# Down projection of the feed-forward as seven products of block sums in place of eight

## The diff under test

The feed-forward has a stage of its own and goes in quarters of 1024 inner units, with four up tiles each. In a quarter the activations u (512 tokens by 1024) and the down weights (1024 by 1024) are cut into 2 by 2 blocks, and the product is made as seven products of blocks, each of 256 tokens by 512 inner units by 512 columns (Winograd's form of Strassen's algorithm), in place of eight. A product takes 24 matmuls of 512 columns: two blocks of 128 tokens, four of 128 inner units, three parts. Three of the products, X1, Z and Y2, use a block of weights as loaded; Y1, X2, X3 and X4 use the sums t1 to t4. GpSimd makes t1, t3 and t4, VectorE makes t2. X1, Z and X4 use plain blocks of activations; the other four use four combinations, which VectorE makes in place in u and which are split like all else. Sums of products that go to two places of x are kept in v, and GpSimd adds v to x or takes it from x. So seven tiles of down weights are split a quarter in place of four. The factor of the norm is spread over all partitions by four small matmuls, and is put on when VectorE takes the output of up from PSUM with the relu; ScalarE squares it, and the additions to x are plain. The twelve idle matmuls at the end of the stage are kept.

```diff
-                if idle is not None:
-
-                    unread = max(j for j in range(len(outs)) if bank[j] == 0)
-                    pe.wait_ge(s.evac_v, done_v[unread])
-                    for _ in range(IDLE_PASSES):
-                        pe.matmul(ps[:, 0, :], idle[:, 0:P], idle, start=True, stop=True)
...
-        def relu2(j):
-
-            def a(e, p, st):
-                if st.k >= 4:
-
-                    e.wait_ge(st.s.evac_v, st.done_v[st.k - 4])
-                st.chain.link(e.activation(tmp[:, st.k % 4, :], p, ACT.Relu))
-                return e.activation(u.hi[:, j, :], tmp[:, st.k % 4, :], ACT.Square)
-
-            def v(e, p, st):
-                t = tmp[:, st.k % 4, :]
-                st.chain.link(e.tensor_tensor(t, t, t, ALU.mult))
-                return e.tensor_tensor(u.lo[:, j, :], t, u.hi[:, j, :].bitcast(F32), ALU.subtract)
-            return dict(a=a, v=v)
...
-        up_tiles = [[tile(t.kc, t.n, t.load, lambda w, n=n: [fm(w, h, 128 * j, P, range(DC), **relu2(2 * n + j)) for j in range(2)])
-                     for n, t in enumerate(up_of(I, l, m))] for m in range(2)]
-        ups, downs = half // P, 8 * half // 512
-        down_tiles = [residual_tiles(I["w_down"][l], u, half // P, weighted(x, inv), m * half, lambda q, m=m: m * (ups + downs) + 4 * q + 3) for m in range(2)]
-        tiles = up_tiles[0] + down_tiles[0] + up_tiles[1] + down_tiles[1]
-        ends = 2 * (ups + downs)
-        tail = rms_beside(C, ring, x, lambda c, i: tmp[:, i, :] if c == 0 else norm_rows_of(ring)[:, i, 0:512], ends - downs // 2 - 4, ends - 4)
-        lead = rms_flips(C, C.gains[2 * l + 1], h, ring)
-        lead.update(src=lambda i, j: x[:, i, j * P:(j + 1) * P])
-        gemm(nc, "mlp", ps, ring, tiles, RING, nxt, lead, side=mean_squares_beside(x, junk, sums, mean, inv, tail), idle=u.hi[:, 0, :])
+        feed_forward(nc, ctx, ps, ring, C, x, I["w_up"][l], I["w_down"][l], C.gains[2 * l + 1], nxt)
...
+QUARTERS, HOMES, IN_TURN = 4, 3, 11
+X1, Z, Y1, X2, Y2, X3, X4 = range(4, 11)
+BANKS = {X1: 0, Z: 2, Y1: 4, X2: 0, Y2: 2, X3: 4, X4: 0}
...
+    h = pair(nc, ctx, "h2", [P, DC, T])
+    a11, a_2, mix = pair(nc, ctx, "a11", [P, 4, 256]), pair(nc, ctx, "a_2", [P, 4, T]), pair(nc, ctx, "a_mix", [P, 4, 4, 256])
+    u, w = sb("u", [P, DC, T]), pair(nc, ctx, "mlp_w", [P, HOMES, SLOT])
+    v = sb("mlp_v", [P, 2, 512])
...
+            def product(m, n, have):
+                pe.wait_ge(s.split, splits(m, n))
+                pe.wait_ge(s.a_lo, 16 * m + have)
+                for i in range(2):
+                    if n == X1:
+                        pe.wait_ge(s.taken, outs(m - 1, X4, i) if m else outs(0, 0, i))
+                    else:
+                        pe.wait_ge(s.taken, outs(m, {Z: 1, Y1: 2, X2: X1, Y2: Z, X3: Y1, X4: X2}[n], i))
+                    if n == X2:
+                        pe.wait_ge(s.copied, 2 * m + i + 1)
+                    for k in range(4):
+                        for q, (lhsT, rhs) in enumerate(products(activations(n, k, i), home(m, n, k, 512))):
+                            mm = pe.matmul(ps[:, BANKS[n] + i, :], lhsT, rhs, start=(k == 0 and q == 0), stop=(k == 3 and q == 2))
+                    mm.then_inc(s.out_done, 1)
...
+            for m in range(QUARTERS):
+                up(m, 0)
+                up(m, 1)
+                if m == 0:
+                    pe.wait_ge(s.ones, 1)
+                    for i in range(TT):
+                        pe.wait_ge(s.diag, i + 1)
+                        pe.matmul(ps[:, 7, i * P:(i + 1) * P], ones[:, :], diag[:, i, :], start=True, stop=True).then_inc(s.spread, 1)
+                up(m, 2)
+                up(m, 3)
+                product(m, X1, 4)
+                product(m, Z, 12)
+                product(m, Y1, 13)
+                product(m, X2, 14)
+                product(m, Y2, 15)
+                product(m, X3, 16)
+                product(m, X4, 12)
...
+            def hi(m, n):
+                src, slot = source(m, n)
+                if n < X1:
+                    act.wait_ge(ready[slot], 16 * (2 * m + 1))
+                elif n in (X1, Z, Y2):
+                    act.wait_ge(ready[slot], 16 * (2 * m + 2))
+                elif n == Y1:
+                    act.wait_ge(s.t1, m + 1)
+                elif n == X2:
+                    act.wait_ge(s.t2, m + 1)
+                elif n == X3:
+                    act.wait_ge(s.t3, m + 1)
+                else:
+                    act.wait_ge(s.t4, m + 1)
+                if number(m, n) >= HOMES:
+                    act.wait_ge(s.out_done, 2 * (number(m, n) - HOMES + 1))
+                act.activation(w.hi[:, number(m, n) % HOMES, :], src, ACT.Copy).then_inc(s.hi_done, 1)
...
+            for m in range(QUARTERS):
+                if m:
+                    hi(m, 2)
+                square(m, 0)
+                plain_hi(m, 0)
+                square(m, 1)
+                if m:
+                    hi(m, 3)
+                plain_hi(m, 1)
+                square(m, 2)
+                plain_hi(m, 2)
+                square(m, 3)
+                hi(m, X1)
+                plain_hi(m, 3)
+                square(m, 4)
+                plain_hi(m, 4)
+                square(m, 5)
+                plain_hi(m, 5)
+                hi(m, Z)
+                for which in (S1, S2, S4, S3):
+                    mixed_hi(m, 0, which)
+                square(m, 6)
+                plain_hi(m, 6)
+                square(m, 7)
+                plain_hi(m, 7)
+                hi(m, Y1)
+                mixed_hi(m, 1, S1)
+                copy(m)
+                hi(m, X2)
+                mixed_hi(m, 1, S2)
+                mixed_hi(m, 1, S4)
+                mixed_hi(m, 1, S3)
+                hi(m, Y2)
+                hi(m, X3)
+                hi(m, X4)
+                if m + 1 < QUARTERS:
+                    hi(m + 1, 0)
+                    hi(m + 1, 1)
...
+            def first_mix(m, half):
+                k1, k2 = slice(2 * half, 2 * half + 2), slice(4 + 2 * half, 6 + 2 * half)
+                dve.wait_ge(s.a_lo, 16 * m + (12 if half else 6))
+                dve.tensor_tensor(u[:, k2, 256:512], u[:, k1, 256:512], u[:, k2, 256:512], ALU.subtract).then_inc(s.combined, 1)
+            def other_mixes(m, half):
+                k1, k2 = slice(2 * half, 2 * half + 2), slice(4 + 2 * half, 6 + 2 * half)
+                n = 8 * m + 4 * half
+                dve.wait_ge(s.combined, n + 1)
+                dve.tensor_tensor(u[:, k1, 256:512], u[:, k1, 0:256], u[:, k1, 256:512], ALU.subtract).then_inc(s.combined, 1)
+                dve.wait_ge(s.combined, n + 2)
+                dve.tensor_tensor(u[:, k1, 0:256], u[:, k2, 256:512], u[:, k1, 0:256], ALU.subtract).then_inc(s.combined, 1)
+                dve.wait_ge(s.combined, n + 3)
+                dve.tensor_tensor(u[:, k2, 0:256], u[:, k2, 0:256], u[:, k1, 0:256], ALU.add).then_inc(s.combined, 1)
...
+            def sum_up(m, n):
+                for i in range(2):
+                    dve.wait_ge(s.out_done, outs(m, n, i))
+                    if n == X2:
+                        dve.wait_ge(s.taken, outs(m, X1, i))
+                    else:
+                        dve.wait_ge(s.added, 6 * m + i + 1)
+                    dve.tensor_tensor(v[:, i, :], v[:, i, :], ps[:, BANKS[n] + i, :], ALU.add).then_inc(s.taken, 1)
+            def second_sum(m):
+                dve.wait_ge(s.split, splits(m, Y1))
+                a, b, c, d = (ring.slots[:, n, :] for n in slots(m))
+                dve.tensor_tensor(a, c, a, ALU.add).then_inc(s.t2, 1)
...
+            for m in range(QUARTERS):
+                if m:
+                    lo(m, 2)
+                take(m, 0)
+                plain_lo(m, 0)
+                take(m, 1)
+                if m:
+                    lo(m, 3)
+                plain_lo(m, 1)
+                take(m, 2)
+                plain_lo(m, 2)
+                take(m, 3)
+                lo(m, X1)
+                plain_lo(m, 3)
+                take(m, 4)
+                plain_lo(m, 4)
+                take(m, 5)
+                plain_lo(m, 5)
+                lo(m, Z)
+                first_mix(m, 0)
+                other_mixes(m, 0)
+                for which in (S1, S2, S4, S3):
+                    mixed_lo(m, 0, which)
+                take(m, 6)
+                plain_lo(m, 6)
+                take(m, 7)
+                plain_lo(m, 7)
+                first_mix(m, 1)
+                lo(m, Y1)
+                mixed_lo(m, 1, S1)
+                second_sum(m)
+                other_mixes(m, 1)
+                lo(m, X2)
+                mixed_lo(m, 1, S2)
+                for i in range(2):
+                    dve.wait_ge(s.copied, 2 * m + i + 1)
+                    dve.tensor_tensor(x[:, i, 0:512], x[:, i, 0:512], v[:, i, :], ALU.add).then_inc(s.taken, 1)
+                mixed_lo(m, 1, S4)
+                mixed_lo(m, 1, S3)
+                drains(m, Z, 0, 0)
```

(84 more changed lines are left out.)

214 lines of the change are left out of this document (added).

## The computation

```python
D_MODEL, SEQ, DEPTH, D_FF = 1024, 512, 2, 4096

def hybrid_layer(x, ...):
    ...
    x = x + mixed @ w_out
    h = rmsnorm(x, norm_mlp)
    return x + jnp.square(jax.nn.relu(h @ w_up)) @ w_down
```

## The kernel as it stood

| what | value |
|---|---|
| time, median of 3 runs | 3350.31 us (3350.21 to 3354.08) |
| profiled execution | 3350.45 us |
| its span | 3348.7 us |
| PE busy | 3167.4 us, 95% |
| VectorE (DVE) busy | 1283.1 us, 38% |
| ScalarE (ACT) busy | 948.0 us, 28% |
| GpSimd (POOL) busy | 237.3 us, 7% |
| mean granted TensorE clock | 0.98 |

### One profiled run, no edit

How to read it: one execution, slowest core, us unless ns; L and a number is a source line. 1 busy time by engine, 2 the same in 40 slices (tenths; PEclk the granted TensorE clock), 3 DMA queues, 4 the chain that set the end, 5 groups by cost and what they waited for, 6 DMA issues and landing times. The chain is left out here.

```text
span 3348.7 us, 39948 instructions
## 1 busy us (share of the span) xinstructions
PE 3167.4 (95%) x16118; PEld 2168.7 (65%) x16118; DVE 1283.1 (38%) x1761; ACT 948.0 (28%) x1543; POOL 237.3 (7%) x363
## 2 busy tenths in 40 slices
PE   6999999999999999999997999999998899999996
PEld 5886688888787568888885476444436557544442
DVE  3425554342522554334356472111116656111113
ACT  3225424132422633323342421000004542000001
POOL 1004200000100410000000200000000320000000
PEclk9999999999999999999997999999998999999999
DMA  6320123321541022332311236999992214799997
GB/s 160 114 63 26 64 88 101 101 88 63 134 136 38 1 88 88 101 99 91 95 32 23 89 138 267 421 422 422 422 412 67 65 52 176 310 421 422 422 422 303
DMA packets 234303, 590.23 MB, mean 176 GB/s; under 512 B 42966, under 2 KB 146332, under 8 KB 185004
## 3 DMA queue, kind: packets, MB, share of 16 engines
q1 hardware_dynamic: 234156, 588.16, 46.9%
HBM read 581.82 MB, written 2.10 MB: 174 GB/s over the span
## 5 line engine op out<-in xcount | busy, mean ns | idle before, releaser
L2624 PE MATMUL ps<-w_ring,xe 128*64 128x512 f32 x1024 | 232.6, 599 | 27.2 <-DMA w_ring<-in_w 22.1
L2624 PE MATMUL ps<-ex_front,xe 128*64 128x512 f32 x1024 | 232.9, 598 | 0.0
L2624 PE MATMUL ps<-ex_front,hidT 128*64 128x512 f32 x1024 | 225.3, 597 | 4.6 <-DMA ex_front<-in_w 2.4
L427 DVE TENSOR_TENSOR mlp_w_lo<-w_ring,mlp_w_hi 128x2048 fp32r<-128x2048 f32 x62 | 142.1, 2292 | 205.3 <-ACT mlp_w_hi L383 205.3
L350 PE MATMUL ps<-h_hi,in_w_hi 128*128 128x512 f32 (+1 forms) x528 | 207.1, 392 | 0.2 <-DVE h_lo L434 0.2
L350 PE MATMUL ps<-h_lo,in_w_hi 128*128 128x512 f32 (+1 forms) x528 | 205.7, 390 | 0.0
L350 PE MATMUL ps<-h_hi,in_w_lo 128*128 128x512 f32 (+1 forms) x528 | 205.6, 389 | 0.0
L350 PE MATMUL ps<-h_hi,mlp_w_hi 128*128 128x512 f32 x512 | 199.6, 390 | 0.4 <-DVE h_lo L434 0.4
L350 PE MATMUL ps<-h_hi,mlp_w_lo 128*128 128x512 f32 x512 | 199.2, 389 | 0.0
L350 PE MATMUL ps<-h_lo,mlp_w_hi 128*128 128x512 f32 x512 | 199.2, 389 | 0.0
L350 PE MATMUL ps<-mlp_w_hi,u_lo 128*128 128x512 f32 x512 | 199.2, 389 | 0.0
(11 more groups left out here) (555 smaller groups left out, 6023.5 us busy)
## 6 DMA issues: line engine op xcount, KB each, us to landing
ex_front<-in_w SPq DMA_DIRECT2D x256, 1024.0 KB, 19.3
w_ring<-in_w SPq DMA_DIRECT2D x128, 1024.0 KB, 22.2
w_ring<-in_w_in SPq DMA_DIRECT2D x32, 1024.0 KB, 5.5
w_ring<-in_w_up SPq DMA_DIRECT2D x32, 1024.0 KB, 5.3
w_ring<-in_w_down SPq DMA_DIRECT2D x32, 1024.0 KB, 5.1
w_ring<-in_cmp_w SPq DMA_DIRECT2D x16, 512.0 KB, 5.1
w_ring<-in_w_out SPq DMA_DIRECT2D x8, 1024.0 KB, 6.1
w_ring<-in_w_o SPq DMA_DIRECT2D x8, 1024.0 KB, 8.8
```

The lines of the kernel that those rows point to most:

```text
L427: dve.tensor_tensor(w.lo[:, home(n), 0:used], ring.slots[:, n % RING, 0:used], w.hi[:, home(n), 0:used].bitcast(F32), ALU.subtract).then_i ...
L2624: mm = pe.matmul(ps[rows, bank + half, :], lhsT, slot(2 * m + a)[:, kk, 512 * half:512 * half + 512], start=(k == 0), stop=(k == DC - 1))
```

## Forecast, written ahead of the run

TensorE was taken to bound both feed-forwards. Matmuls saved (-43), waits (+36) and the norm's spread (+4) gave -3 us, taken as -12 for better overlap: 3338 us, range 3310 to 3372.

## Timing with the edit

Change in run time: +1.2%.

The changed kernel took 3387.28 us (median of 4 runs, 3385.44 to 3395.91), the kernel before 3351.41 us beside it: ratio 1.0125, 95% interval 1.0107 to 1.0143. It is slower by about 36 us, where 12 us less were forecast. The profiled execution took 3386.54 us, its span is 3384.5 us.

The account below looks back on a forecast made before the run.

Parts of the forecast that it names:

- The matmuls saved: Down projections: 24 fewer TensorE matmuls a quarter, 5.4 us; 43.4 us over eight quarters, all on the path.
- the work crowds behind the last up tile: Each quarter, fifth to eighth activation: VectorE's in-order splits, mixes and low parts pile up, making Z about 2 us late.
- strongest way to the other side: Quarters: GpSimd beside VectorE slows both, waits grow to 8 us each, kernel near 3375 us; slower overall given 0.25.
- the term for TensorE's waits: Products of each quarter: TensorE waits 4.5 us for VectorE's in-order work, 36 us over eight quarters.
- GpSimd's results would be in time: Weight sums on GpSimd: about 5 us each, t1 and t3 early, t4 with 15 us of room.
- Z 2 us late, X2 1 us and Y2 1.5 us: Products of a quarter: delays from VectorE's queue of splits, mixes, a weight sum and short additions, each about that size.
- its sum of -3 us: Whole kernel: -43 for matmuls, +36 for waits, +4 for the spread of the norm.
- VectorE's hand-offs might overlap better: Whole kernel: allowance for better overlap than counted, taking the forecast change from -3 to -12 us.
- The 2 us a layer: Spread of the norm in the feed-forwards: a guessed allowance of 2 us a layer, 4 us in the sum.

## Afterwards

### Why the prediction was wrong

The prediction gave 3338 us, with a range of 3310 to 3372, and faster as the likelier side; measured were 3387.28 us against 3351.41 us for the kernel before, slower by 36 us.

The names used here: a feed-forward goes in quarters, and in each of them seven block products follow the up tiles, X1, Z, Y1, X2, Y2, X3 and X4. Four of them multiply sums of weight blocks: t1, t3 and t4, made by GpSimd, and t2, made by VectorE. A mix is a VectorE combination of two blocks of activations, a take is VectorE's reading of an output of up from PSUM, and a weight split its making of the low part of a weight tile.

**The main cause.** GpSimd's weight sums stop VectorE. A 128x2048 sum takes GpSimd 4.7 to 5.0 us, and each of the 24 VectorE instructions with two SBUF inputs that started while one ran, one beside each sum, ended only about 0.55 us after it. The sum t4 starts when VectorE has finished t2, just as VectorE goes into the mixes behind which the product X2 becomes ready: a mix of 0.69 us became one of 4.99 us. With that one sum cut to 8 of its 2048 columns, which leaves most of t4 out, the kernel took 3345.72 us, 41.6 us less, and TensorE's waits before X2 fell from 17.8 to 2.1 us in a feed-forward. With all three sums made by VectorE, and the whole result computed, it took 3351.78 us, 35.5 us less, though VectorE then had 6.9 us more work in a quarter. So the load of VectorE was not the main matter; the engine beside it was. The Trainium skill, page SBUF — State Buffer, section Who interferes with whom, says that a VectorE instruction with two SBUF inputs contends with a GpSimd instruction that reads SBUF, and that whichever issues first holds the shared ports for the whole instruction. The trace agrees: 4.99 us beside a sum, 0.69 us without, and 0.69 us for a take from PSUM in the midst of a sum.

**What was right.** The matmuls saved were: 96 in a feed-forward at 0.2266 us, 21.7 us, 43.4 us for the kernel. That the work crowds behind the last up tile, and that Z and X2 come late, was right as well; these are the two places where TensorE waits. The prediction's strongest way to the other side, GpSimd beside VectorE slowing both, was the mechanism that came true: it put 8 us of waits on a quarter, and 7.8 were measured. Its 3375 us fell 12 short of the 3387, since it had no term for the low clock.

**The step that failed.** It is the term for TensorE's waits, 4.5 us a quarter and 36 us in all, which took VectorE's own order for their only cause. The prediction checked whether GpSimd's results would be in time (t1 and t3 early, t4 with 15 us of room). They were. In its sum it did not ask what VectorE does while the sums run, and left that to the rival. The waits measured 62 us (31.1 in a feed-forward), and were made up otherwise: it had Z 2 us late, X2 1 us and Y2 1.5 us by VectorE's order, which with all three sums cut short costs 0.5 us before Z and 0.7 before X2 in the later quarters and nothing before Y2; the rest is GpSimd and the first quarter. The prediction then went from its sum of -3 us to -12 us, as VectorE's hand-offs might overlap better. That was so in the runs without GpSimd's sums, but beside them the waits came out longer than in the sum, and the step went the wrong way.

**The first quarter was not timed by itself.** A quarter's cost was multiplied by eight. But the outputs of up can be taken only when the norm's factor is spread, at 509.75 us, 24 us into the stage, so VectorE starts late with all else: 8.7 us of waiting before Z against 1.5 in the other quarters. With the spread's matmuls moved ahead of the fourth output of up, this wait fell to 3.2 us and a feed-forward from 378.1 to 374.7 us. With GpSimd's sums cut short as well it fell to 0.5 us, and the earlier spread was then worth 6.0 and 7.5 us in the two feed-forwards. The 2 us a layer that the prediction guessed for the spread were too low.

**The low clock was not in the sum.** TensorE's granted clock was 1.00 in both feed-forwards of the kernel before. In the changed one it fell to 0.50 during the wait of 8.7 us in the first quarter (0.88 on average between 530 and 574 us), and fell again in each later quarter, around the wait of 5.0 us before X2. Matmuls then stand further apart, 0.427 us from one to the next in place of 0.227, which cost 8.8 us in a feed-forward and some 17.6 us in the kernel; with the fourth sum cut short it was 2.4 us in a feed-forward, and with the sums on VectorE and the early spread no product ran at the low clock. The Trainium skill, page TensorE: Matmul & The Clock Gate, section What's actually happening, gives the two levels as 1.2 and 2.4 GHz; the trace agrees, with granted clocks of 0.50 and 1.00.

**What gives the rest.** Both feed-forwards together grew by 44.4 us, and the kernel's span by 35.8 us: the unchanged stages took 8.6 us less. They hold stretches at the low clock too, 138.7 us in the kernel before and 123.9 in the changed one; over the profiles of all eight kernels the time outside the feed-forwards (2627.8 to 2638.2 us) goes nearly in step with that low-clock time (123.9 to 152.3 us). Why these stretches change is not shown. The kernel before alone took 3337.94 to 3353.82 us in its repeated runs, with mean granted clocks of 0.982 to 0.978, so a good part may be plain scatter. This movement also hid the gain of the earlier spread, which the feed-forwards show (6.8 us) and the median does not (1.7 us).

**What is left of the expected gain.** With the sums on VectorE and the early spread the kernel took 3337.53 us beside 3344.08 us for the kernel before, ratio 0.9974 (0.9960 to 0.9989). So seven products can be faster, by some 7 us (4 to 13 by the interval) of the 43 that the matmuls give. In a feed-forward there are 7.6 us of short waits, and 5 to 6 us more between the last product and the next stage: 3.5 us of them are a longer wait for the first of 32 transposes (4.3 us against 0.8), and about 2 us the transposes themselves, which now run in part at the low clock (5.35 and 6.18 us against 3.69). With most of the three GpSimd sums left out in place of made by VectorE it was 3325.66 us. What makes the longer wait at that end was not tried.

### What to carry to other kernels

Before work goes to GpSimd because it is idle, ask what VectorE does while it runs: here its instructions with two SBUF inputs stood still until GpSimd's single instruction was over, up to 4.3 us, and the trace counted that as VectorE's busy time. Look for equal instructions of unequal length, and compare their ends with GpSimd's. A sum that costs VectorE 2.28 us may be cheaper there than one of 5 us beside it. And time the first round of a pipeline by itself: what it has to wait for, the steady rounds do not show.

### What the runs showed of the hardware that was not expected

- A VectorE instruction that stands behind GpSimd is recorded as running: 4.99 us for 0.69 us of work, starting inside GpSimd's 5.00 us and ending 0.55 us behind them. The takes, with one input in PSUM, were not touched (0.68 to 0.69 us during a sum, 16 of them).
- Short additions on GpSimd do it as well. A scaling of x by a column, with one large SBUF input, took VectorE 1.69 us beside one of them and 0.75 us otherwise, and a split of weights took up to 3.38 us in place of 2.29.
- GpSimd seems to wait too. Its sums took 4.73, 4.97 and 5.00 us when a VectorE instruction with two SBUF inputs had 0.25, 0.47 and 0.52 us still to run at their start. Less that remainder all three are 4.5 us: an estimate of the sum alone, from these rows.
- One 5.0 us wait a quarter costs more than itself. With the fourth sum cut short, 15.7 us of waits went out of a feed-forward and 6.4 us of low clock with them.
- Stages that a change does not touch moved by up to 10 us between the profiles (2627.8 to 2638.2 us) as their time at the low clock did (125.2 and 152.3 us in those two), so a difference of a few microseconds is read from the stretch that was changed.
